# A decoder block on 8 cores: the out projection multiplies fp32 as it is, without high and low parts

### Which function is being tuned?

```python
def reference(...):                      # cut to what surrounds the change
    u = rms_norm(h, g_mix[i])
    z = u @ w_in[i]                      # z_lru, z_gate, z_pool
    xc = causal_dwconv(z_lru, w_conv_lru[i], b_conv_lru[i])
    y_lru = rg_lru(xc, ...) * jax.nn.gelu(z_gate)
    y_pool = multiscale_pool(z_pool, w_pool[i], b_pool[i], pool_scale[i])
    h = h + jnp.concatenate([y_lru, y_pool], axis=-1) @ w_out[i]      # the out projection, 1024 x 1024
    v = rms_norm(h, g_ffn[i])
    up = causal_dwconv(v @ w_up[i], w_conv_ffn[i], b_conv_ffn[i])
    h = h + (jax.nn.gelu(gate) * val) @ w_down[i]
    q = rms_norm(h, g_ple[i])
    h = h + jax.nn.sigmoid(q @ w_ple_gate[i] + b_ple_gate[i]) * (p[i] @ w_ple_proj[i])
    return rms_norm(h, g_final)
```

### What was edited?

Out multiplies `whole` (the fp32 panels as they landed) by `Y` in fp32, one product per weight tile where there were three. The tiles out_high, out_low, Yhi and Ylo go, and with them the instructions of ScalarE and DVE that wrote them; Y moves to where Yhi was. TensorE waits for the panel's landing, for the pooled Y and for the gated Y as they are. The first four panels of the up projection are split right after G's gelu and the gated Y, no more between the results of Out.

```diff
@@ -194,8 +194,8 @@
         wl_lo = place("wl_lo", [P, DT, LRU], F32R, w0 + DT * LRU * 4)
 
         tile = WIN * 4
-        Yhi = place("Yhi", [P, DT, WIN], F32R, x0)
         zp_at = x0 + aligned(DT * tile)
+        Y = place("Y", [P, DT, WIN], F32, x0)
         ZPS = place("ZPS", [P, GROUPS, WINP], F32, zp_at)
         ZP = [ZPS[:, m, :] for m in range(GROUPS)]
         assert zp_at + GROUPS * WINP * 4 <= x0 + PIECES * PANEL * 4
@@ -208,9 +208,7 @@
         behind += PLE_TILES * OWN * 4
         means = place("means", [P, P], F32, behind)
         behind += P * 4
-        Y = place("Y", [P, DT, WIN], F32, behind)
-        Ylo = place("Ylo", [P, DT, WIN], F32R, behind)
-        assert behind + DT * tile <= w0 + 2 * DT * LRU * 4
+        assert behind <= w0 + 2 * DT * LRU * 4
 
         gw = place("gw", [P, 2 * GROUPS, P])
 
...
@@ -631,8 +625,8 @@
 
             for half in range(2):
                 for i in range(DT // 2):
-                    n = DT // 2 * half + i
-                    pe.wait_ge(out_lo_done, n + 1)
+                    n = AT["out", half, i]
+                    pe.wait_ge(whole_in[n], 16)
                     for e in range(2):
                         m = 2 * i + e
                         if half == 0:
@@ -640,12 +634,12 @@
                         for c in range(GROUPS):
                             k = OUT_ORDER[half * GROUPS + c]
                             if half == 0:
-                                pe.wait_ge(po_ready, c + 1)
+                                pe.wait_ge(po_raw, c + 1)
                             else:
                                 pe.wait_ge(y_ready, c + 1)
                             w = slice((c * 2 + e) * P, (c * 2 + e + 1) * P)
-                            mm = products(ps[:, m, 0:WIN], out_high[n][:, w], out_low[n][:, w], Yhi[:, k, :],
-                                          Ylo[:, k, :], half == 0 and c == 0, half == 1 and c == GROUPS - 1)
+                            mm = pe.matmul(ps[:, m, 0:WIN], whole[n][:, w], Y[:, k, :],
+                                           start=half == 0 and c == 0, stop=half == 1 and c == GROUPS - 1)
                         step(mm, "out", half, m)
             for m in PP_LAST:
                 embedding(m)
@@ -733,30 +727,13 @@
                         act.wait_ge(pe_step, home_free(n))
                 else:
 
-                    half, i = divmod(n - NATIVE + 3, DT // 2)
-                    act.wait_ge(pe_step, STEP["out", half, 2 * i + 1])
+                    act.wait_ge(scanned, PAIRS * LAST)
                 a.activation(high(n)[:], raw[slot(n)][:], ACT.Copy).then_inc(panel_hi, 1)
-
-            def out_panel_high(i):
-                act.wait_ge(whole_in[AT["out", 0, 0] + i], 16)
-                if 3 <= i < 3 + RING:
-                    act.wait_ge(scanned, PAIRS * LAST)
-                elif i == 3 + RING:
-                    act.wait_ge(pe_step, STEP["G", PIECES - 1])
-                a.activation(out_high[i][:], whole[AT["out", 0, 0] + i][:], ACT.Copy).then_inc(out_hi_done, 1)
 
             def pooled_raw(m):
                 act.wait_ge(pe_step, STEP["pool", m])
                 a.activation(Y[:, GROUPS + m, :], ps[:, GROUPS + m, 0:WIN], ACT.Identity, bias=pbs[:, m:m + 1],
                              scale=col("pool_scale", m)).then_inc(po_raw, 1)
-
-            def pooled_high(m):
-                act.wait_ge(po_raw, m + 1)
-                a.activation(Yhi[:, GROUPS + m, :], Y[:, GROUPS + m, :], ACT.Copy).then_inc(po_hi, 1)
-
-            def y_high(m):
-                act.wait_ge(y_raw, m + 1)
-                a.activation(Yhi[:, m, :], Y[:, m, :], ACT.Copy).then_inc(y_hi, 1)
 
             def x_high(t, first=0, last=PIECES):
                 for i in range(first, last):
@@ -877,8 +854,6 @@
             last_conv_begun(1)
             sigmoids(LAST, 0)
             tanhs(LAST, 0)
-            for i in range(3):
-                out_panel_high(i)
             sigmoids(LAST, 1)
             tanhs(LAST, 1)
             for p in range(PAIRS):
@@ -890,13 +865,8 @@
                 a.activation(PP[:, m, :], ps[:, m % GROUPS, 0:OWN], ACT.Copy).then_inc(pp_kept, 1)
 
 
-            for i in range(3, 3 + PAIRS):
-                out_panel_high(i)
             for m in range(GROUPS):
                 pooled_raw(m)
-                if m:
-                    pooled_high(m - 1)
-            pooled_high(GROUPS - 1)
             for m in range(DT // 2):
                 keep_pp(m)
             for p in range(PAIRS):
@@ -904,11 +874,8 @@
                 a.activation(G[:, 2 * p:2 * p + 2, :], G[:, 2 * p:2 * p + 2, :], ACT.Gelu_apprx_tanh
                              ).then_inc(gelu_done, 1)
 
-            for m in range(GROUPS):
-                y_high(m)
-            for i in range(3 + PAIRS, DT):
-                out_panel_high(i)
-            hi(NATIVE)
+            for n in range(NATIVE, NATIVE + RING):
+                hi(n)
 
             def tile_high(n, m):
 
@@ -935,8 +902,6 @@
 
             for m in range(DT):
                 tile_high(0, m)
-                if m in (2, 4, 6):
-                    hi(NATIVE + m // 2)
             for m in PP_LAST:
                 keep_pp(m)
             for m in range(DT):
@@ -1288,13 +1253,6 @@
                                 rstd[LAST % 2][:, AT_WIN:CHUNK].unsqueeze(1).broadcast_to([P, 2, WIN]), ALU.mult
                                 ).then_inc(g_out, 1)
 
-            def out_panel_low(i):
-                dve.wait_ge(out_hi_done, i + 1)
-                v.tensor_tensor(out_low[i][:], whole[AT["out", 0, 0] + i][:], f32(out_high[i][:]), ALU.subtract
-                                ).then_inc(out_lo_done, 1)
-
-            for i in range(3):
-                out_panel_low(i)
             recurrence(LAST, 0)
             dve.wait_ge(pe_step, STEP["G", PIECES - 1])
             own_gate(0)
@@ -1302,26 +1260,15 @@
             gate_input(LAST, 1)
             scan_begun(LAST, 1)
             scan_input(LAST, 1)
-            for m in range(GROUPS):
-                dve.wait_ge(po_hi, m + 1)
-                v.tensor_tensor(Ylo[:, GROUPS + m, :], Y[:, GROUPS + m, :], f32(Yhi[:, GROUPS + m, :]), ALU.subtract
-                                ).then_inc(po_ready, 1)
             scan(LAST, 1)
-            out_panel_low(3)
-            out_panel_low(4)
             dve.wait_ge(dve_chain, chain.k)
             dve.wait_ge(scanned, PAIRS * CHUNKS)
             for m in range(GROUPS):
                 dve.wait_ge(gelu_done, m // 2 + 1)
                 v.tensor_tensor(Y[:, m, :], S[LAST % 2][m // 2][:, m % 2, AT_WIN:CHUNK], G[:, m, :], ALU.mult
-                                ).then_inc(y_raw, 1)
-            for m in range(GROUPS):
-                dve.wait_ge(y_raw, m + 1)
-                dve.wait_ge(y_hi, m + 1)
-                v.tensor_tensor(Ylo[:, m, :], Y[:, m, :], f32(Yhi[:, m, :]), ALU.subtract).then_inc(y_ready, 1)
-            for i in range(3 + PAIRS, DT):
-                out_panel_low(i)
-            lo(NATIVE)
+                                ).then_inc(y_ready, 1)
+            for n in range(NATIVE, NATIVE + RING):
+                lo(n)
 
             def tile_low(n, m):
                 width = WIN if n == 0 else OWN
@@ -1344,8 +1291,6 @@
                 v.tensor_tensor(H[:, m, :], ps[:, m, 0:WIN], H[:, m, :], ALU.add).then_inc(h_ready, 1)
                 if m:
                     tile_low(0, m - 1)
-                if m in (3, 5, 7):
-                    lo(NATIVE + m // 2)
             tile_low(0, DT - 1)
             for m in range(1, DT):
                 dve.wait_ge(squared, m + 1)
```

More of the change, by code:

```diff
@@ L263, in build @@
         assert len(whole) == NATIVE
[L264 to L267, removed]
         pg_hi = [place(f"pg_hi{i}", [P, PANEL], F32R, x0 + i * PANEL * 4) for i in range(PG_AHEAD)]
```

### What does the profiler show before the change?

How to read it: one execution, slowest core, us unless ns; L and a number is a source line. 1 busy time by engine, 2 the same in 40 slices (tenths; PEclk the granted TensorE clock), 3 DMA queues, 4 the chain that set the end, 5 groups by cost and what they waited for, 6 DMA issues and landing times.

```text
span 435.2 us, 7086 instructions; the slowest of 8 cores (432.7 to 435.2 us)
## 1 busy us (share of the span) xinstructions
PE 421.5 (97%) x2795; PEld 380.9 (88%) x2795; DVE 342.6 (79%) x536; ACT 287.6 (66%) x442; POOL 36.3 (8%) x46
## 2 busy tenths in 40 slices
PE   7999999999999999999999999999999999999992
PEld 5788676787767778999999999999999999999991
DVE  3783966999969999777999898888889676655544
ACT  3757699995498775476677666666665655545552
POOL 0000613436000100000000000000000000100000
PEclk9999999999999999999999999999999999999997
DMA  7999897039563900143566555555655688971003
GB/s 175 339 305 329 259 321 282 2 88 301 191 151 117 290 1 2 48 146 104 167 196 212 172 168 170 178 187 194 194 183 170 185 245 246 270 204 50 0 2 96
DMA packets 20768, 75.49 MB, mean 173 GB/s; under 512 B 2304, under 2 KB 2432, under 8 KB 20480
## 3 DMA queue, kind: packets, MB, share of 16 engines
q1 hardware_dynamic: 20736, 75.05, 56.3%
HBM read 73.99 MB, written 1.05 MB: 172 GB/s over the span
## 4 chain that ended last, share of the span: by engine, by line
PE 84%; DVE 8%; DMA 3%; ACT 2%; issue 1%; SPq 0%; DVEq 0%
PE ps L482 77%; PE ps L526 5%; DMA opening<-first 3%; DVE S L1165 1%; DVE X L1132 1%; DVE I L1150 1%; PE ps L513 1%; PE ps L719 1%; PE ps L611 1%; DVE out_low L1293 1%; DVE WS L1271 1%; DVE I L1156 1%; DVE I L1143 1%; ACT R L829 0%; DVE OUT L1438 0%
## 5 line engine op out<-in xcount | busy, mean ns | idle before, releaser
L482 PE MATMUL ps<-Uhi,whi 128*128 128x258 f32 (+1 forms) x416 | 118.3, 284 | 0.0
L482 PE MATMUL ps<-Ulo,whi 128*128 128x258 f32 (+1 forms) x416 | 118.3, 284 | 0.0
L482 PE MATMUL ps<-Uhi,wlo 128*128 128x258 f32 (+1 forms) x416 | 117.8, 283 | 0.0
L1075 DVE TENSOR_TENSOR wlo<-raw,whi 128x1024 fp32r<-128x1024 f32 x76 | 90.9, 1221 | 21.7 <-ACT whi L738 21.1
L738 ACT ACTIVATE whi<-raw 128x1024 fp32r<-128x1024 f32 x76 | 79.1, 1052 | 18.6 <-PE ps L482 16.4
L482 PEld LDWEIGHTS ps<-Uhi,wlo 128*128 128x128 f32 x416 | 78.9, 190 | 0.0
L482 PEld LDWEIGHTS ps<-Uhi,whi 128*128 128x128 f32 x416 | 78.8, 189 | 0.1
L482 PEld LDWEIGHTS ps<-Ulo,whi 128*128 128x128 f32 x416 | 78.7, 189 | 0.1
L482 PE MATMUL ps<-Fhi,wlo 128*128 128x256 f32 x192 | 53.8, 280 | 0.0
L482 PE MATMUL ps<-Fhi,whi 128*128 128x256 f32 x192 | 53.6, 279 | 0.0
L482 PE MATMUL ps<-Flo,whi 128*128 128x256 f32 x192 | 53.6, 279 | 0.0
(11 more groups left out here) (164 smaller groups left out, 742.8 us busy)
## 6 DMA issues: line engine op xcount, KB each, us to landing
raw<-panels SPq DMA_DIRECT2D x80, 512.0 KB, 4.5
whole<-panels SPq DMA_DIRECT2D x19, 512.0 KB, 9.8
xraw<-x_chunks SPq DMA_DIRECT2D x12, 512.0 KB, 10.6
opening<-first SPq DMA_DIRECT2D x7, 512.0 KB, 13.2
rows<-x_rows SPq DMA_DIRECT2D x6, 512.0 KB, 17.1
R<-x_rows SPq DMA_DIRECT2D x3, 512.0 KB, 18.7
S<-x_rows SPq DMA_DIRECT2D x3, 512.0 KB, 20.2
xs<-x_own SPq DMA_DIRECT2D x1, 1096.0 KB, 13.8
```

The source lines that it names most:

```text
L482: mm = pe.matmul(out, w, x, start=first and i == 0, stop=last and i == 2)
L1075: v.tensor_tensor(low(n)[:], raw[slot(n)][:], f32(high(n)[:]), ALU.subtract).then_inc(panel_lo, 1)
```

### What were the times without the change?

| | before |
|---|---|
| time, median of 3 runs | 438.97 us (438.58 to 439.1) |
| the profiled execution | 437.32 us, span 435.2 us on its slowest core |
| PE busy (matmuls) | 421.5 us, 97% of the span |
| DVE busy | 342.6 us, 79% |
| ACT busy | 287.6 us, 66% |
| chain that ended last | PE 84%, DVE 8%, DMA 3%, ACT 2% |

### Faster or slower?

The kernel now needs 0.57% more time.

| | before | after |
|---|---|---|
| time, median of 4 runs | 438.77 us (438.25 to 439.1) | 441.25 us (440.54 to 441.92) |
| ratio to before | | 1.0057, 95% interval 1.0041 to 1.0072 |
| the profiled execution | 437.32 us, span 435.2 us | 441.92 us, span 439.8 us |
| PE busy | 421.5 us | 426.6 us |
| DVE busy | 342.6 us | 331.2 us |

The change makes the kernel slower by 2.48 us, although it takes 11.4 us of work from DVE and 10.0 us from ScalarE. Some executions, among them one of the first experiment's kernel (489.45 us), ran with a lowered clock on some cores and took longer; times, ratios and intervals are of the others, and of a run that has no others only stages at full clock are read.

A forecast was written before the change was run, and what follows sets the result against it. TensorE was taken to set the end in and behind Out: start near 163.1 us plus 27.8 us gives 190.9 against 188.3, about 2.6 us later, so 441.5 us, range 440.3 to 442.6.

The forecast's parts named there:

- The price of the products: In Out, 64 fp32 products at G's 0.435 us each take 27.8 us against 23.29: 4.5 us more on the path.
- The earlier start: Ahead of Out, without the low parts TensorE's waits of 0.71 and 0.96 us go; Out starts 1.7 to 2 us earlier.
- Nothing comes back behind Out: Behind Out, some 12 us each freed on ScalarE and DVE buy nothing; TensorE is busy throughout the up projection.
- The sum: At Out's end: 163.1 + 27.8 = 190.9 us against 188.3, about 2.6 us later.
- The way in which it could have been faster: Out's fp32 records nearer 0.188 us than G's 0.217: Out 24.1 us, kernel 437.9 us; chance of faster 0.04.

The follow-up runs named there:

- the first experiment: The kernel before with Out's three products replaced by one fp32 product, all split work kept and waited for: 443.53 us against 438.42, ratio 1.0117.

### Why was the prediction right?

What was claimed, point by point.

**The price of the products: right.** Out's three fp32r products per weight tile gave way to one unsplit fp32 product, 64 in all. The prediction took the price of an unsplit fp32 product from a stage that already ran it at the same width, G, whose 32 products of 258 columns fill 13.92 us, 0.435 us each, and set it against 0.364 us for the three fp32r products. Out after the change took 27.89 us for 64 products, 0.436 us each; before it took 23.29 us. This is the main cause of the measured outcome: one fp32 product is dearer than the three fp32r products that it replaces. With the products changed alone, all split work kept, the kernel took 443.53 us against 438.42, slower by 1.17% (0.88 to 1.47%).

The chain of the kernel after has the same two kinds at 512 columns, which gives the price per column:

```profile
75.79 10.92 PE ps L476 x48
...
143.53 3.43 PE ps L520 x8
```

L476 are here 48 fp32r products, 0.2275 us each; L520 are four fp32 products in eight records, 0.858 us each. Against the products of 258 columns (0.1197 us in the kernel with only the split work gone, 22.98 us for 192; 0.436 us in the kernel after, 27.89 us for 64) that is (0.2275 - 0.1197) / 254 = 0.42 ns per column for fp32r, and (0.858 - 0.436) / 254 = 1.66 ns for fp32: 3.9 times as much. The Trainium skill, "FP8 and Floating Point Precision", section "TensorE Precision Notes", says that true FP32 takes 4 passes through the array; the trace agrees with 3.9 times an fp32r product, if that is one pass. So three products cost less than one as long as their fixed part is small, and at 258 columns they cost 0.36 against 0.436 us.

**The earlier start: right in kind, a little short in size.** The prediction had Out start 1.7 to 2 us earlier without the split work, from the two waits of TensorE for DVE ahead of Out, 0.71 us for G (late because out_low stood ahead of the last recurrence on DVE) and 0.96 us for the low part of Y. From the pool's first product to Out's first it was 7.27 us before and 5.19 us after, 2.08 us. The trace counts 1.67 us of that as idle time of TensorE; the 0.41 us left over lie beside the two waits (from the first pool product to the first embedding product it was 2.61 us before and 1.74 after, from there to Out 4.66 and 3.45). Where no wait stands between two stages, the last record of one and the first of the next overlap: by 0.16 us ahead of the embedding products and by 0.17 ahead of Out in the kernel after. The embedding products themselves took 3.62 us after and 3.69 before. So a wait cost more here than the idle time that the trace shows, and the prediction had little room for that. With the split work alone taken out and three products kept (the value of the out projection left out), the kernel took 436.4 us against 438.42, faster by 0.45% (0.31 to 0.59%), and Out started 5.0 us behind the pool.

**Nothing comes back behind Out: right.** The prediction gave the work freed on DVE and ScalarE, some 12 us each, no worth behind Out. It was 11.4 and 10.0 us, and from the end of Out to the end of DVE's last instruction it is 242.98 us before and after. In the up projection TensorE is busy 5.00 of 5.00 us in both traces, so work freed on the other two engines is not on the path. Splitting the first panels of the up projection at their old, later places left TensorE without a wait behind Out too, on the core that was read; the time of that kernel at full clock was not shown.

**The sum: right.** 2.6 us were expected, for 441.5 us. From the pool's first product to the end of Out the trace has 2.69 us more, and the time is 441.25 us against 438.77, 2.48 us more. The two parts measured alone, 4.86 us more and 2.23 us less on the path, add up to 2.63 us. That the sum is nearer than its terms is in part luck: counted from its first product Out took 28.06 us and not 27.8, 4.77 us more than before and not 4.5, and it started 2.08 us earlier and not 1.9, so that two shortfalls of some 0.2 to 0.3 us offset each other.

**The way in which it could have been faster**, as the prediction had it, was that Out's fp32 records follow each other at the pace of a weight load, 0.188 us, and not at G's 0.217. They did not: 27.89 us over 128 records is 0.218 us.

### What carries over to other kernels?

Before a split of fp32 into high and low parts is taken out, price one fp32 product against three fp32r ones in a stage of the same kernel and width that already runs unsplit; here it was 0.436 against 0.36 us. The work that a split costs on VectorE and ScalarE is worth only what TensorE waits for it: here 2.1 us of more than 20 us of instructions, all of it ahead of the stage, in two waits that the trace names. If that is so, take the split work off the path (another order on VectorE) and keep the three products. No such order was run; with the split work gone and the three products kept the kernel was 0.45% faster at full clock, which is an estimate of the most that an order can give.

### What did the runs show of the hardware that was not expected?

In executions in which the chip lowered the clock, the granted clock went to 0.81 for some microseconds at a time and back to 1.00, with TensorE busy in all the stretches at 0.81 that were read. On one core that did the split work and multiplied Out in fp32 it was 1.00 from 120 to 138 us, 0.81 from 140 to 144 us (the end of the projection P and the products behind it), 1.00 from 146 to 150 us, 0.81 from 152 to 156 us (within G) and 1.00 from 158 to 196 us. All products of this core from 122.5 us to the end of Out are fp32, and those of Out, from 166 to 194 us, kept 1.00. In the kernel that keeps three fp32r products in Out and leaves out its split work, on a core of such an execution, it was 0.81 also in the up and down projections, which are fp32r (from 222 to 230 us, from 244 to 254 and from 268 to 278, with 1.00 from 236 to 240 and from 260 to 264), and the long stretch of these took 215.13 us where it is 202.89 at full clock. So the kind of product does not tell where the clock falls; the cause stays open.
